# First loads in halves on two queues, and seven token blocks per x tile in the opening loop

## The edit

The first x tile and the first weight tile, and the second x tile, are loaded in halves of 512 columns: ScalarE's queue issues both halves of x0, the first half of x1 and all of x2; SyncE issues the first eight columns of the constants, both halves of w0, the second half of x1, the other constants and the rest. `high` and `low` parts of x0 and w0 are made in halves too. TensorE starts at the first halves with token blocks 0 to 3, then does blocks 4 to 6; the loop then has seven blocks per x tile, and the column sums stand ahead of its last x tile.

```diff
--- before.py
+++ after.py
@@ -92,6 +92,7 @@
 ITEMS += [("w", w) for w in range(4, NW)]
 ITEM_OF_W = {n: i for i, (kind, n) in enumerate(ITEMS) if kind == "w"}
 ITEM_OF_X = {n: i for i, (kind, n) in enumerate(ITEMS) if kind == "x"}
+FIRST_X, FIRST_W, SECOND_X, THIRD_X = ITEM_OF_X[0], ITEM_OF_W[0], ITEM_OF_X[1], ITEM_OF_X[2]
 
 
 def whole(w):
@@ -249,6 +250,9 @@
 
         raw_in = [sem(f"raw_in{j}") for j in range(RAWS + LATE_RAWS)]
         w_high, low_v, low_g, w_used = sem("w_high"), sem("low_v"), sem("low_g"), sem("w_used")
+        gain_in, first_x_in, first_x_high, first_x_low = sem("gain_in"), sem("first_x_in"), sem("first_x_high"), sem("first_x_low")
+        second_x_in = sem("second_x_in")
+        first_w_in, first_w_high, first_w_low = sem("first_w_in"), sem("first_w_high"), sem("first_w_low")
         cols_sem, mats_sem, masks_sem, pad_sem = sem("cols_in"), sem("mats_in"), sem("masks_in"), sem("pad_in")
         ones_set, eps_set, gq_set = sem("ones_set"), sem("eps_set"), sem("gq_set")
         const_r, wf_high, wf_low = sem("const_r"), sem("wf_high"), sem("wf_low")
@@ -362,14 +366,19 @@
                     sp.wait_ge(score_free, SB_HALO + H)
                 kind, n = ITEMS[i]
                 sp.dma_start(raw[RAW[i]], xt[n] if kind == "x" else wall[n]).then_inc(raw_in[RAW[i]], 16)
-            sp.dma_start(cols[:], cols_in).then_inc(cols_sem, 16)
-            for i in range(3):
+            first = raw[RAW[FIRST_W]]
+            sp.dma_start(cols[:, 0:KT], cols_in[:, 0:KT]).then_inc(gain_in, 16)
+            sp.dma_start(first[:, 0:HALF], wall[0][:, 0:HALF]).then_inc(first_w_in, 16)
+            sp.dma_start(first[:, HALF:W], wall[0][:, HALF:W]).then_inc(raw_in[RAW[FIRST_W]], 16)
+            sp.dma_start(raw[RAW[SECOND_X]][:, HALF:W], xt[1][:, HALF:W]).then_inc(raw_in[RAW[SECOND_X]], 16)
+            sp.dma_start(cols[:, KT:NCOLS], cols_in[:, KT:NCOLS]).then_inc(cols_sem, 16)
+            for i in range(THIRD_X + 1, RAWS):
                 load(i)
             sp.dma_start(mats[:], mats_in[:, 0:2, :]).then_inc(mats_sem, 16)
             sp.dma_start(stage_t[:, 0:2 * P].rearrange("p (a b) -> p a b", a=2), mats_in[:, 2:4, :]).then_inc(masks_sem, 16)
             sp.dma_start(hmask[:], hmask_in).then_inc(masks_sem, 16)
             sp.dma_start(o_t[0:H, 0:S], pad_in).then_inc(pad_sem, 16)
-            for i in range(3, len(ITEMS)):
+            for i in range(RAWS, len(ITEMS)):
                 if i == ITEM_OF_W[WIDX["k", 2]]:
 
                     sp.wait_ge(f_dve, 3)
@@ -614,28 +623,31 @@
             pe.wait_ge(ones_set, 1)
             for n in range(WARM):
                 pe.matmul(pv[:, 0:P], ones[:], ones[:], start=True, stop=True)
-            pe.wait_ge(w_high, 2)
-            for part in range(3):
-                if part == 1:
-                    pe.wait_ge(*low_done(ITEM_OF_X[0]))
-                elif part == 2:
-                    split_ready(pe, 0)
-                for t in range(6):
-                    pe.matmul(v_bank[t], xhl[:, 0, part % 2, t * P:(t + 1) * P], parts(0)[part // 2][:, 0:HALF], start=part == 0, stop=False)
+            pe.wait_ge(first_x_high, 1)
+            pe.wait_ge(first_w_high, 1)
+            for ts, last in ((range(4), False), (range(4, TB - 1), True)):
+                for part in range(3):
+                    if last:
+                        pe.wait_ge(*low_done(FIRST_X))
+                    elif part == 1:
+                        pe.wait_ge(first_x_low, 1)
+                    elif part == 2:
+                        pe.wait_ge(first_w_low, 1)
+                    for t in ts:
+                        pe.matmul(v_bank[t], xhl[:, 0, part % 2, t * P:(t + 1) * P], parts(0)[part // 2][:, 0:HALF], start=part == 0, stop=False)
             for kt in range(1, KT):
+                if kt == KT - 1:
+
+                    pe.wait_ge(sq_added, KT - 1)
+                    for t in range(TB):
+                        mm = pe.matmul(pv[:, t:t + 1], prob_buf[2][:, t * P:(t + 1) * P], ones[:, 0:1], start=True, stop=True)
+                    mm.then_inc(col_summed, 1)
                 pe.wait_ge(*low_done(ITEM_OF_X[kt]))
                 split_ready(pe, kt // 2)
-                for t in range(6):
+                for t in range(TB - 1):
                     mm = v_sb(t, [kt])
                     if kt == KT - 1:
                         mm.then_inc(v_done, 1)
-
-            pe.wait_ge(sq_added, KT - 1)
-            pe.wait_ge(ones_set, 1)
-            for t in range(TB):
-                mm = pe.matmul(pv[:, t:t + 1], prob_buf[2][:, t * P:(t + 1) * P], ones[:, 0:1], start=True, stop=True)
-            mm.then_inc(col_summed, 1)
-            v_sb(6, range(KT)).then_inc(v_done, 1)
 
             pe.wait_ge(wf_low, 1)
             pe.wait_ge(col_ln, 1)
@@ -885,16 +897,19 @@
                     act.wait_ge(raw_in[RAW[i]], 16 * RAW_FILLS[i])
                     kind, w = ITEMS[i]
                     t = raw[RAW[i]]
+                    part = slice(HALF if i in (FIRST_X, FIRST_W) else 0, W)
                     if kind == "x":
-                        act.activation(xhl[:, w, 0, :], t, ACT.Copy, scale=cols[:, CG_MIX + w:CG_MIX + w + 1]).then_inc(w_high, 1)
+                        act.activation(xhl[:, w, 0, part], t[:, part], ACT.Copy, scale=cols[:, CG_MIX + w:CG_MIX + w + 1]).then_inc(w_high, 1)
                     else:
 
                         if PREV[w] is not None:
                             act.wait_ge(w_used, PREV[w] + 1)
                         elif slot_of(w)[0] == "x":
                             act.wait_ge(w_used, WIDX["branch", 0])
-                        act.activation(parts(w)[0], t, ACT.Copy).then_inc(w_high, 1)
-                    if i and ITEMS[i - 1][0] == "x":
+                        act.activation(parts(w)[0][:, part], t[:, part], ACT.Copy).then_inc(w_high, 1)
+                    if i == FIRST_W + 1:
+                        square(FIRST_X)
+                    elif i > FIRST_W and ITEMS[i - 1][0] == "x":
                         square(i - 1)
                 high_at[0] = max(high_at[0], n)
 
@@ -1065,10 +1080,22 @@
                 act.activation(otmp_h[0:HD, :, :], pvh[HD:P, :, 0, :], ACT.Copy)
                 act.activation(otmp_h[HD:P, :, :], pvh[0:HD, :, 1, :], ACT.Copy).then_inc(h_half, 1)
 
+            first = raw[RAW[FIRST_X]]
+            act.dma_start(first[:, 0:HALF], xt[0][:, 0:HALF]).then_inc(first_x_in, 16)
+            act.dma_start(first[:, HALF:W], xt[0][:, HALF:W]).then_inc(raw_in[RAW[FIRST_X]], 16)
+            act.dma_start(raw[RAW[SECOND_X]][:, 0:HALF], xt[1][:, 0:HALF]).then_inc(second_x_in, 16)
+            act.dma_start(raw[RAW[THIRD_X]], xt[2]).then_inc(raw_in[RAW[THIRD_X]], 16)
             act.preload_act_table_set("natural_log_exp_and_others")
+            act.wait_ge(gain_in, 16)
+            act.wait_ge(first_x_in, 16)
+            act.activation(xhl[:, 0, 0, 0:HALF], first[:, 0:HALF], ACT.Copy, scale=cols[:, CG_MIX:CG_MIX + 1]).then_inc(first_x_high, 1)
+            act.wait_ge(first_w_in, 16)
+            act.activation(parts(0)[0][:, 0:HALF], raw[RAW[FIRST_W]][:, 0:HALF], ACT.Copy).then_inc(first_w_high, 1)
+            high_to(FIRST_W + 1)
+            act.wait_ge(second_x_in, 16)
+            high_to(FIRST_W + 2)
             act.wait_ge(cols_sem, 16)
             act.wait_ge(eps_set, 1)
-            high_to(2)
             act.activation(wf[:, :, 0:4, :], wf_full, ACT.Copy).then_inc(wf_high, 1)
             high_to(13)
             act.wait_ge(col_summed, 1)
@@ -1280,13 +1307,14 @@
                         continue
                     kind, w = ITEMS[i]
                     t = raw[RAW[i]]
+                    part = slice(HALF if i in (FIRST_X, FIRST_W) else 0, W)
                     dve.wait_ge(w_high, HIGH_COUNT[i])
                     if kind == "x":
-                        dve.scalar_tensor_tensor(out=xhl[:, w, 1, :], in0=t, scalar=cols[:, CG_MIX + w:CG_MIX + w + 1],
-                                                 in1=xhl[:, w, 0, :].bitcast(F32), op0=ALU.mult, op1=ALU.subtract).then_inc(low_v, 1)
+                        dve.scalar_tensor_tensor(out=xhl[:, w, 1, part], in0=t[:, part], scalar=cols[:, CG_MIX + w:CG_MIX + w + 1],
+                                                 in1=xhl[:, w, 0, part].bitcast(F32), op0=ALU.mult, op1=ALU.subtract).then_inc(low_v, 1)
                     else:
                         hi, lo = parts(w)
-                        dve.tensor_tensor(lo, t, hi.bitcast(F32), ALU.subtract).then_inc(low_v, 1)
+                        dve.tensor_tensor(lo[:, part], t[:, part], hi[:, part].bitcast(F32), ALU.subtract).then_inc(low_v, 1)
                 low_at[0] = max(low_at[0], n)
 
             def low_through(*key):
@@ -1446,9 +1474,15 @@
                 dve.tensor_tensor(gates[m], pjb[GATE_BANK[m]][:, 0:T], rown[:], ALU.mult).then_inc(g_scaled, 1)
 
             dve.memset(eps, EPS).then_inc(eps_set, 1)
+            dve.wait_ge(first_x_high, 1)
```

(7 more changed lines are left out.)

## The program it belongs to

```python
h = rms_norm(x, g_mix[layer])
proj = h @ w_in[layer]                       # (1024, 1024) @ (1024, 5128)
v_sb = split_heads(proj[..., OFF_SB + 2 * SB_WIDTH:OFF_FOX], N_SB_HEADS)   # 512 columns
...
y_sb = merge_heads(stick_breaking_attention(q_sb, k_sb, v_sb)) @ w_o_sb[layer]
y_fx = merge_heads(forgetting_attention(q_fx, k_fx, v_fx, log_f)) @ w_o_fox[layer]
mixed = gates[:, :, 0] * y_sb + gates[:, :, 1] * y_fx
x = x + mixed @ w_out[layer]
h = rms_norm(x, g_ffn[layer])
u = causal_depthwise_conv(h @ w_up[layer], conv_w[layer], conv_b[layer])
gate, val = u[..., :D_FF], u[..., D_FF:]
x = x + (jax.nn.silu(gate) * val) @ w_down[layer]
```

## Baseline

| what | value |
|---|---|
| device time, median of 3 runs | 463.23 us (463.12 to 463.92) |
| the profiled execution's own time | 462.49 us |
| its span on the slowest core | 460.7 us |
| TensorE matmul busy | 452.1 us (98%) |
| TensorE weight load busy | 400.9 us (87%) |
| VectorE busy | 275.4 us (60%) |
| ScalarE busy | 245.6 us (53%) |
| GpSimd busy | 24.3 us (5%) |
| moved by DMA | 74.45 MB, mean 162 GB/s |
| DMA share from 400 to 440 us | 0.98 |
| the last addition of squares ends | 36.66 us |

### Profiler output for the unedited kernel

The page is one execution under the profiler, slowest core; times in us unless marked ns, Lnnn a source line. Parts: engine busy times, 40 slices in busy tenths (PEclk is TensorE's granted clock), DMA queues, the critical chain, the costliest instruction groups (busy, mean ns, idle before and its releaser), DMA issues.

```text
span 460.7 us, 7670 instructions; the slowest of 8 cores (458.8 to 460.7 us)
## 1 busy us (share of the span) xinstructions
PE 452.1 (98%) x2998; PEld 400.9 (87%) x2998; DVE 275.4 (60%) x497; ACT 245.6 (53%) x416; POOL 24.3 (5%) x31
## 2 busy tenths in 40 slices
PE   6999999999999999999999999999999999999996
PEld 6888768888888897999888888998999999999994
DVE  2591425697977996534276565773333667666765
ACT  4790445689888957532263735464043544454463
POOL 1000000220201430000000000000000000000000
PEclk9899999999999999999999999999999999999999
DMA  7873003070202122022025161655999999999981
GB/s 213 269 256 123 2 0 93 3 248 26 92 1 91 46 89 97 1 91 92 1 97 177 64 211 46 189 206 146 309 315 332 294 322 310 322 322 308 325 287 46
DMA packets 21763, 74.45 MB, mean 162 GB/s; under 512 B 2352, under 2 KB 3776, under 8 KB 21728
## 3 DMA queue, kind: packets, MB, share of 16 engines
q1 hardware_dynamic: 19360, 68.91, 46.0%
q10 hardware_dynamic: 2368, 5.06, 3.4%
HBM read 73.40 MB, written 0.56 MB: 161 GB/s over the span
## 4 chain that ended last, share of the span: by engine, by line
PE 87%; DVE 7%; DMA 3%; ACT 2%; issue 1%; SPq 0%; DVEq 0%; ACTq 0%
PE project L424 16%; PE scores L424 15%; PE project L461 6%; PE project L462 6%; PE project L463 6%; PE turn_and_values L844 5%; PE project L429 3%; PE project L431 3%; PE project L430 3%; PE turn_and_values L549 3%; PE scores L535 3%; PE scores L429 2%; PE scores L431 2%; PE scores L430 2%; DVE prob L1355 2%; PE turn_and_values L567 2%
## 5 line engine op out<-in xcount | busy, mean ns | idle before, releaser
L461 PE MATMUL project<-x_split,ring_h 128*128 128x512 f32 x112 | 45.8, 409 | 0.0
L463 PE MATMUL project<-x_split,ring_l 128*128 128x512 f32 x112 | 44.0, 393 | 0.0
L462 PE MATMUL project<-x_split,ring_h 128*128 128x512 f32 x112 | 44.0, 392 | 0.0
L424 PEld LDWEIGHTS project<-own_x_scaled,raw 128*128 128x128 f32 x336 | 39.4, 190 | 3.0 <-DVE prob L1446 1.7
L424 PE MATMUL project<-own_x_scaled,raw 128*128 128x130 f32 x336 | 40.9, 276 | 0.1
L424 PEld LDWEIGHTS scores<-token_scale,raw 128*128 128x128 f32 x336 | 39.2, 190 | 0.7
L424 PE MATMUL scores<-token_scale,raw 128*128 128x130 f32 x336 | 39.7, 274 | 0.0
L1238 ACT ACTIVATE prob<-stage,cols 128x128 f32<-128x128 f32 x44 | 19.3, 486 | 29.3 <-DVE stage L1648 29.3
L429 PE MATMUL project<-ring_h,x_split 128*128 128x256 f32 (+1 forms) x112 | 33.2, 296 | 0.0
L431 PE MATMUL project<-ring_h,x_split 128*128 128x256 f32 (+1 forms) x112 | 32.9, 294 | 0.0
L430 PE MATMUL project<-ring_l,x_split 128*128 128x256 f32 (+1 forms) x112 | 32.9, 294 | 0.0
(11 more groups left out here) (255 smaller groups left out, 1028.4 us busy)
## 6 DMA issues: line engine op xcount, KB each, us to landing
raw<-in_wall SPq DMA_DIRECT2D x105, 512.0 KB, 6.0
attn_out<-in_wall SPq DMA_DIRECT2D x9, 512.0 KB, 6.5
raw<-in_xt SPq DMA_DIRECT2D x8, 512.0 KB, 6.8
cum<-in_wall SPq DMA_DIRECT2D x8, 512.0 KB, 6.0
raw<-neg_cum_forget ACTq DMA_DIRECT2D x4, 512.0 KB, 5.0
cum<-neg_cum_forget ACTq DMA_DIRECT2D x4, 512.0 KB, 5.5
prob<-in_xt ACTq DMA_DIRECT2D x1, 520.0 KB, 4.0
out<-attn_out ACTq DMA_DIRECT2D x1, 256.0 KB, 2.1
```

Of the source, the lines that this page charges most:

```text
L424: mm = pe.matmul(o[:, 0:T], raw[RAW[i]][:, kt * P:(kt + 1) * P], moving[:, kt, :], start=kt == first, stop=kt == last)
L461: pe.matmul(pjb[c], hi[:, kt, :], xh, start=kt == 0, stop=False)
L462: pe.matmul(pjb[c], hi[:, kt, :], xl, start=False, stop=False)
L463: mm = pe.matmul(pjb[c], lo[:, kt, :], xh, start=False, stop=kt == KT - 1)
```

## Timing with the edit

The edit hardly moved the run time (-0.4%).

| | before | after |
|---|---|---|
| device time, median of 9 runs each | 464.04 us (462.26 to 465.29) | 462.58 us |
| ratio after / before | | 0.996, 95% interval 0.9942 to 0.9978 |
| the profiled execution's own time | 462.49 us | 462.15 us |
| its span on the slowest core | 460.7 us | 460.4 us |

By the ratio the kernel became faster by about 1.9 us (0.4% of 464.04; by its interval 1.0 to 2.7 us); the two medians differ by 1.5 us. 4.0 us had been forecast, and the time lies above the forecast range of 457.9 to 461.2 us. One run of after took 481.04 us with a lower clock on two cores of one die; it is left out of the ratio.

What follows compares the result with a forecast made beforehand. TensorE was taken to bound the kernel, busy 98% of the span. The second tile 3.5 us earlier, plus 0.7 us for three more multiplications, less about 0.2 for small waits, gave 4.0 us: 459.2 us, range 457.9 to 461.2.

Steps and rivals of the forecast that it cites:

- the 0.7 us for three more products ahead of the second x tile: Opening: the seventh block puts three more multiplications behind the second tile's earlier start, adding 0.7 us to the gain.
- The first term of the sum: Opening: the second x tile's products start 3.5 us earlier, at 12.1 us instead of 15.61.
- The start at 7.19 us: Opening: first halves land near 5.0 us, high parts ready near 6.2, so the warm-up's end at 7.19 replaces 9.76.
- The second x tile near 9.3 us, its low part at 11.8, "just in time": Opening: 1.6 MB into the stream, it lands near 9.3 us; low part near 11.8, before 21 multiplications end at 12.1.
- The clock back at full speed: Opening: without the 2.57 us idle and 0.66 clock, 21 multiplications take 4.9 us; 18 had taken 5.85.
- the strongest way to end slower: Opening: uneven queues delay the second x tile, the clock falls, the last third doesn't move along, 465 us; slower 0.03.
- The 15.61 us at which the second x tile's products started before: Opening before: the first 18 multiplications last from 9.76 to 15.61 us, the start that the sum compares with 12.1.
- Seven blocks in the loop: Opening loop: the seventh block only moves into the loop; 21 multiplications per x tile, 4.9 us, all others the same.
- The shift reaches the end: Behind the opening: everything waits only for TensorE and the last third's loads move along, so the 4.0 us arrives.

Runs made afterwards that it cites:

- the later runs: Six follow-up kernels, four on one chip and two on another, each timed beside the kernel before on its own chip (465.19 and 464.24 us).

## Looking back

### Why the prediction was wrong

The forecast was 4.0 us of gain, 459.2 us; measured were about 1.9 us (ratio 0.996, 0.9942 to 0.9978) and 462.58 us. The direction and the place were right, and so was the 0.7 us for three more products ahead of the second x tile. The first term of the sum, that the second tile starts 3.5 us earlier, was wrong: in the mean core its products started 0.2 us later (13.96 and 14.15 us).

The main cause of the measured outcome: the first product came 1.4 us earlier in the mean core (8.07 us instead of 9.47), but the second x tile now landed at 11.1 to 12.6 us instead of 9.3 to 10.5, so the early start turned into a wait for it. Here and below, "lost" is what the stretch from the first product to the first product of the forget gates behind the opening loop takes beyond the 40.85 us of its own work, 168 products and the column sums. After the change 1.41 us were lost per core, to the wait for the second x tile and to the clock that fell behind it on one core; before it was 0.96 us, mostly on three cores that waited 0.8 to 1.8 us for the third x tile and the weight tile split behind it. The net, 0.95 us in the mean core and 0.9 in the latest core of these traces, with a second trace of the kernel before 1.1 and 1.8, agrees with the 1.0 to 2.7 us of the times. When the wait was taken out of the changed kernel (all products of the loop reading the first tile), the loss was 0.21 us on average and the time 2.5 us under the kernel before. When the third x tile was only issued behind the second instead of beside it, the loss was 0.25 us.

What was gained came from elsewhere than the sum had it. Although the second tile started no earlier, three more products stand ahead of it (0.7 us per core), and the waits for the third x tile are gone (0.5 to 0.6 us per core); the clock lost behind the new wait on one core took about 0.2 back.

Point by point:

- **The start at 7.19 us: the step failed in its size.** It held that both first halves are there near 5.0 us, since 0.55 MB had moved in 5 us before, and that the warm-up ends at 7.19. The first half of the weight tile landed at 5.3 to 8.4 us on the eight cores (middle 7.2), and the warm-up of the same 20 multiplications ended at 7.1 to 8.7 us. On five cores the warm-up did set the start, as forecast, but 7.19 was one core's value; on the other three TensorE waited another 0.7 to 2.0 us for the weight half's high part. The bytes of the first 5 us had been read on one core as if all went to the two halves, with other loads behind them on both queues. The first product moved by 1.4 us, not by 2.6.
- **The second x tile near 9.3 us, its low part at 11.8, "just in time" for the end of 21 products at 12.1: the step that failed most.** Its products started at 13.7 to 15.2 us. The forecast took bytes in the order of need, 1.6 MB into the stream. But the halves go down two queues, and the third x tile, 0.5 MB that nobody needs yet, runs beside the second half of the second. The tile's second half landed at 11.1 to 12.6 us; the whole tile had landed at 9.3 to 10.5 before. With the third tile moved behind it landed at 9.7 to 11.1. This agrees with the Trainium skill, page "DMA: Bandwidth & Descriptors", section "Queues, rings and completion order": each DMA engine takes turns between the queues that have work for it, packet by packet, so an order of need within one queue is not an order between two.
- **The clock back at full speed: true of the start, wrong of what follows.** The slowest core after was the one whose first product came earliest, at 6.88 us. It ran out of work at 12.0, waited 2.13 us, and then did eight products in 3.5 us at steps of about 0.43 us, nearly twice the normal 0.233, at a granted clock of 0.52 (the level of 1.2 GHz), which cost 1.6 us. The forecast had named just this, a late second x tile and a falling clock, as the strongest way to end slower, at 465 us, and had given slower a chance of 0.03; it came in part and took a part of the gain.
- **The 15.61 us at which the second x tile's products started before, and from which the sum began: read on one core, and taken for the kernel.** The slowest core had a granted clock of 0.66 from 10 to 15 us; the other seven began the second tile at 13.2 to 14.1 us. After the change they begin it at 13.7 to 15.2 us, so it was not earlier at all in the middle core (13.9 and 14.1), and only the three more products ahead of it count. What the slowest core could give back, 1.6 us of clock, comes back only if no core loses it in another place; in the trace after one core still did. That is the rule and not the exception: on the two chips of the later runs the slowest core of the kernel before had a mean granted clock of 0.996 or less in 57 of 60 executions, and after the change it had in 8 of 9.
- **Seven blocks in the loop: right, as a filler.** It adds no work and removes none. With the loads of before it gave a ratio of 0.9981 (0.996 to 1.0003) on its own; the new loads and splits with six blocks gave 1.0018 (0.9998 to 1.0037), since the earlier start without the seventh block only made the wait longer (3.10 us lost per core). The whole gave 0.996. These ratios have intervals of 0.2% each way and are not all from one chip; the mean span of all cores is clearer, 0.45 us less (0.4 each way) with the seven blocks alone and 1.0 us more (0.4) with the loads alone. So the loads pay only together with the seventh block.
- **The shift reaches the end: right.** With 3.7 us of products left out right behind the loop of the kernel before, the time fell by 4.4 us (3.1 to 5.6), and the distance from there to the last up-projection by 3.8 us.

What stays open: how much of the times' 1.9 us is the mean shift and how much rarer losses of clock. The time is that of the slowest of eight cores, and which core loses the clock differs from one execution to the next. Of the cores in the executions that the ratios count, 16 of 64 had a mean granted clock of 0.996 or less after the change, and 98 of 224 and 76 of 240 in the kernel before on the two chips of the later runs; their spans are 1.6 to 2.3 us longer than the others'. These means don't say where in the kernel the clock was lost, and the kernel before was not recorded core by core beside the changed one.

### What to carry to other kernels

An earlier start is worth only what the second load allows: write down when each of the first tiles lands, and the first wait that remains sets the gain. When loads go to two queues, give the second queue nothing that isn't needed until the first has its urgent tiles; here one 512 KB load moved behind took the loss in the opening loop from 1.4 to 0.25 us, though the whole time, 0.9952 of the kernel before with that move and 0.996 without it, is too coarse to show a difference. Read the opening on all cores before summing: the slowest core of one execution can carry a loss that the others don't have.

### What the runs showed of the hardware

- Starting earlier can cost the clock. The core with the earliest first product (6.88 us) had the latest end of the opening (51.70), since its wait of 2.13 us was followed by eight products at 0.43 us a step; core 6 of the same execution waited 1.07 us and lost nothing of the kind. With the new loads but six blocks, a wait of 2.58 us was followed by such steps too; in the kernel before, waits of 2.57 and 3.49 us ahead of the first product were, and one of 1.25 us was not. The length of the wait does not decide alone: in the second trace of the kernel before a core waited 2.48 us and kept its clock, while the 2.13 us above cost it.
- Cores of one execution differ by microseconds in the same first load: the first half of the weight tile, issued at 1.2 us everywhere, landed between 5.3 and 8.4 us. The same 20 warm-up multiplications took 6.1 to 7.7 us. Their steps show why: the trace has 40 instructions for them, which first follow each other by 0.21 us and then by 0.11, and the change comes at 4.1 us on the core that took 6.1 and at 7.5 us on the core that took 7.7. The profile's row gives a granted clock of 1.00 from the start, so in the warm-up the steps tell more than the row.
- On one queue the 512 KB tiles landed in order, at 7.0, 8.6 and 10.0 us on core 1 of the kernel before, about 1.5 us apart.
